# Folding a norm into the first FFN chunks, and loading the mLSTM maxima as repeated rows

### What does this kernel compute?

```python
def rmsnorm(x, g):
    x32 = x.astype(F32)
    y = x32 * lax.rsqrt(jnp.mean(x32 * x32, axis=-1, keepdims=True) + EPS)
    return (y * g.astype(F32)).astype(x.dtype)

def modulate(xn, shift, scale):
    return xn * (1 + scale) + shift

def swiglu(h, w_g, w_u, w_d):
    return (jax.nn.silu(h @ w_g) * (h @ w_u)) @ w_d
...
    # in mlstm_scan
    d_log = jnp.where(mask, cum[..., :, None] - cum[..., None, :] + ig[..., None, :], -jnp.inf)
    inter_log = cum + m_prev[..., None]
    m_row = jnp.maximum(inter_log, jnp.max(d_log, axis=-1))
    s = jnp.exp(d_log - m_row[..., None]) * jnp.einsum('bhnld,bhnsd->bhnls', q, k)
    w_int = jnp.exp(inter_log - m_row)
...
    # in reference
        h = modulate(rmsnorm(x, norm_ffn_g[l]), sh2, sc2)
        if l % 2 == 0:
            x = x + g2 * swiglu(h, ffn_w_gate[i], ffn_w_up[i], ffn_w_down[i])
```

### What was edited?

Scan: the maxima (`mx`) are stored to DRAM at the end of the side phase. In the scan SP loads them for each unit with every row repeated over 128 partitions, into a ring of four, POOL adds the mask in place, and ACT takes the exponential from there. PE has no maxima products any more. The order of its work is changed: the transposes of unit u+1 stand between the two output products of unit u, and the scores of unit u+1 between unit u's outputs and its state updates. The updates write banks of their own.

FFN: the norm phase is gone. Its loads, scaling and splitting are in the FFN's first product phase, where the first two chunks are written out by token group: both chunks for group 0, then for group 1, then for group 2. The loop takes the other 20 chunks. The load of the modulation weights shares its memory with x and starts after the splitting.

```diff
@@ -684,6 +684,10 @@
                     sp.dma_start(bs[:, :], io["sgu_b"][l].rearrange("g a -> a g")).then_inc(wsl, 16)
                 for j in range(NPIECE + (1 if ctx_out else 0)):
                     piece(j)
+                sp.wait_ge(stk, 1)
+                for d in range(2):
+                    sp.dma_start(S["mx_d"][4 * d:4 * d + 4, :], mx[32 * d:32 * d + 4, :]).then_inc(mxs, 16)
+                sp.wait_ge(mxs, 32)
 
             @block.gpsimd
             def _(pool):
...
+        g_q, g_mx = ph.sem("masked_q_ready"), ph.sem("max_rows_masked")
+        RING = 4
+        mxr = ph.sb("max_rows", [P, RING, NH, P])
+        mld = [ph.sem(f"max_rows_loaded{s}") for s in range(RING)]
...
             @block.tensor
             def _(pe):
-                for u in range(U):
+
+                def turn(u):
                     d, n, t = unit(u)
-
                     if u >= 1:
                         pe.wait_ge(a_kdt, u)
                         pe.wait_ge(v_kw, u)
+                    if u >= 2:
+                        pe.wait_ge(v_st, u - 1)
                     nc.tensor.transpose(ps[:, KT, 0:P], kd[:, d, t], c("ident"))
                     for j in range(2):
-                        x = nc.tensor.transpose(ps[:, TR, (j + 1) * P:(j + 2) * P], FM[:, mk[j], t], c("ident"))
+                        x = nc.tensor.transpose(ps[:, TR, j * P:(j + 1) * P], FM[:, mk[j], t], c("ident"))
                     x.then_inc(pe_tr, 1)
 
-                    if u >= 1:
-                        pe.wait_ge(a_ex, u)
-                    nc.tensor.matmul(ps[:, MB, :].rearrange("p (h t) -> p h t", t=P), c("ident"),
-                                     c("negF" if d == 0 else "negB").unsqueeze(1).to_broadcast([P, NH, P]), start=True, stop=False, skip_group_check=True)
-                    for h in range(NH):
-                        x = nc.tensor.matmul(ps[:, MB, h * P:(h + 1) * P], sel8[32 * d:32 * d + 4, 4 * d + h, :], mx[32 * d:32 * d + 4, t],
-                                             start=False, stop=(h == NH - 1), skip_group_check=True)
-                    x.then_inc(pe_mb, 1)
+                def mlstm_scores(u):
+                    d, n, t = unit(u)
                     if u >= 1:
                         pe.wait_ge(v_w, u)
                     pe.wait_ge(g_q, u + 1)
@@ -1004,15 +1006,27 @@
                         x = nc.tensor.matmul(ps[:, SM, j * 256:(j + 1) * 256], FM[:, mk[j], t],
                                              qm[:, d, 2 * j:2 * j + 2, :].rearrange("p a b -> p (a b)"), start=True, stop=True)
                     x.then_inc(pe_sm, 1)
+
+                def gla_scores(u):
+                    d, n, t = unit(u)
                     if u >= 1:
-                        pe.wait_ge(v_st, u)
-                    else:
-                        pe.wait_ge(v_init, 1)
+                        pe.wait_ge(v_sg, u)
+                    pe.wait_ge(g_q, u + 1)
                     nc.tensor.matmul(ps[:, SG, :], kd[:, d, t], qg[:, d, :, :].rearrange("p a b -> p (a b)"),
                                      start=True, stop=True).then_inc(pe_sg, 1)
+
+                turn(0)
+                mlstm_scores(0)
+                gla_scores(0)
+                for u in range(U):
+                    d, n, t = unit(u)
+                    following = u + 1 < U
+                    pe.wait_ge(v_init, 1)
                     if u >= 1:
                         pe.wait_ge(v_og, u)
                         pe.wait_ge(v_om, u)
+                    if u >= 2:
+                        pe.wait_ge(v_st, u - 1)
                     nc.tensor.matmul(ps[:, OG, 0:256], qd[:, d, t], Sp[:, d, :], start=True, stop=False, skip_group_check=True)
                     for j in range(2):
                         nc.tensor.matmul(ps[:, OC, j * 130:(j + 1) * 130], FM[:, mq[j], t], Sm[:, d, j, :], start=True, stop=True)
@@ -1021,17 +1035,23 @@
                         x = nc.tensor.matmul(ps[:, OG, h * HD:(h + 1) * HD], sg[:, d, h, :], TM[:, n, h * HD:(h + 1) * HD],
                                              start=False, stop=(h == NH - 1), skip_group_check=True)
                     x.then_inc(pe_og, 1)
+                    if following:
+                        turn(u + 1)
                     pe.wait_ge(v_w, u + 1)
                     for h in range(NH):
                         x = nc.tensor.matmul(ps[:, OI, h * 65:(h + 1) * 65], ex[:, d, h, :], vx[:, n, h, :], start=True, stop=True)
                     x.then_inc(pe_om, 1)
-
-                    pe.wait_ge(a_kdt, u + 1)
-                    pe.wait_ge(v_og, u + 1)
-                    nc.tensor.matmul(ps[:, OG, 256:512], kdt[:, d, :], TM[:, n, 0:256], start=True, stop=True)
+                    if following:
+                        mlstm_scores(u + 1)
+                        gla_scores(u + 1)
+
+                    if u >= 1:
+                        pe.wait_ge(v_st, u)
+                    pe.wait_ge(a_kdt, u + 2 if following else u + 1)
+                    nc.tensor.matmul(ps[:, KT, 256:512], kdt[:, d, :], TM[:, n, 0:256], start=True, stop=True)
                     pe.wait_ge(v_kw, u + 1)
                     for j in range(2):
-                        x = nc.tensor.matmul(ps[:, SG, j * 130:(j + 1) * 130], kw[:, d, 2 * j:2 * j + 2, :].rearrange("p a b -> p (a b)"),
+                        x = nc.tensor.matmul(ps[:, UM, j * 130:(j + 1) * 130], kw[:, d, 2 * j:2 * j + 2, :].rearrange("p a b -> p (a b)"),
                                              vx[:, n, 2 * j:2 * j + 2, :].rearrange("p a b -> p (a b)"), start=True, stop=True)
                     x.then_inc(pe_u, 1)
 
@@ -1043,17 +1063,23 @@
                         act.wait_ge(pe_u, u - 1)
                     act.wait_ge(pe_tr, u + 1)
                     nc.scalar.copy(kdt[:, d, :], ps[:, KT, 0:P]).then_inc(a_kdt, 1)
-                    act.wait_ge(pe_mb, u + 1)
+                    act.wait_ge(g_mx, u + 1)
                     for h in range(NH):
-                        x = nc.scalar.activation(ex[:, d, h, :], ps[:, MB, h * P:(h + 1) * P], ACT.Exp,
+                        x = nc.scalar.activation(ex[:, d, h, :], mxr[:, u % RING, h, :], ACT.Exp,
                                                  bias=tg[:, n, 0, d, h:h + 1], scale=-1.0)
                     x.then_inc(a_ex, 1)
 
-            if l == 1:
-                @block.sync
-                def _(sp):
+            @block.sync
+            def _(sp):
+                if l == 1:
                     with nc.allow_non_contiguous_dma(reason="a column set as a vector"):
                         sp.dma_start(cols(S["g2_d"]), S["mod"][:, 1, 40:48, 0]).then_inc(filled, 16)
+                for u in range(U):
+                    d, n, t = unit(u)
+                    if u >= RING:
+                        sp.wait_ge(a_ex, u - RING + 1)
+                    sp.dma_start(mxr[:, u % RING, :, :], S["mx_d"][4 * d:4 * d + 4, t].unsqueeze(0).to_broadcast([P, NH, P])).then_inc(mld[u % RING], 16)
+                if l == 1:
                     sp.wait_ge(filled, 16)
 
             @block.gpsimd
...
+                    pool.wait_ge(mld[u % RING], 16 * (u // RING + 1))
+                    nc.gpsimd.tensor_tensor(mxr[:, u % RING, :, :], mxr[:, u % RING, :, :],
+                                            c("negF" if d == 0 else "negB").unsqueeze(1).to_broadcast([P, NH, P]), ALU.add).then_inc(g_mx, 1)
...
                     dve.wait_ge(pe_u, u + 1)
-                    nc.vector.scalar_tensor_tensor(out=dsg[:, :], in0=ps[:, OG, 256:512], scalar=em[:, d, 2, n:n + 1], in1=c("blockg"),
+                    nc.vector.scalar_tensor_tensor(out=dsg[:, :], in0=ps[:, KT, 256:512], scalar=em[:, d, 2, n:n + 1], in1=c("blockg"),
                                                    op0=ALU.mult, op1=ALU.mult)
-                    nc.vector.tensor_tensor(dsm[:, :, :], ps[:, SG, 0:260].rearrange("p (a b) -> p a b", b=130),
+                    nc.vector.tensor_tensor(dsm[:, :, :], ps[:, UM, 0:260].rearrange("p (a b) -> p a b", b=130),
...
-def phase_norm_split(nc, S, name, xT, hh, hl, l, which, groups):
...
+        FIRST = [(g, s) for g in range(len(GROUPS)) for s in range(2)]
...
+                def load_x(g):
+                    t0, n = GROUPS[g]
+                    sp.dma_start(xT[:, :, t0:t0 + n], S["xT_d"][:, :, t0:t0 + n]).then_inc(xl[g], 16)
+
+                load_x(0)
+                for s in range(2):
+                    for kind in range(2):
+                        sp.dma_start(wst[:, s, kind, :, :], srcs[kind][:, :, s * P:(s + 1) * P]).then_inc(wl[s], 16)
+                    load_x(s + 1)
+                sp.wait_ge(h_lo, KD * len(GROUPS))
+                sp.wait_ge(ada_mm, 1)
+                sp.dma_start(ada_w.rearrange("p k n -> p (k n)"), io["ada_packed"][1, 0]).then_inc(ada_ld, 16)
+                with sp.Fori(1, NC // 2) as i:
                     for s in range(2):
                         sp.wait_ge(split, i * 2 + (s + 1))
                         for kind in range(2):
```

(134 more changed lines are left out.)

### What did one profiled run look like?

One profiled execution on the slowest core, in us unless ns is written; L12 is line 12 of the kernel. 1 busy time (PEld: TensorE's weight loads), 2 busy tenths in 40 slices (PEclk: granted clock), 3 DMA queues, 4 the chain that ended last, 5 costly groups with the idle time before them and its releaser, 6 DMA issues. The chain is left out here.

```text
span 5300.3 us, 62249 instructions
## 1 busy us (share of the span) xinstructions
PE 4911.6 (93%) x23448; PEld 4002.3 (76%) x23449; DVE 2886.4 (54%) x2935; ACT 2189.5 (41%) x2253; POOL 296.0 (6%) x303
## 2 busy tenths in 40 slices
PE   6998896999999899897799999999999999999994
PEld 5876665888888678576688888888888888888883
DVE  4367643111133356674764549984696454558476
ACT  3242322111132233313654438773675343446364
POOL 1002210000000010122000000000000000000001
PEclk8998997999999899898899999999999999999996
DMA  5320354222255442104775559995797555569576
GB/s 201 111 85 8 114 189 129 99 96 88 75 191 184 147 141 88 35 1 150 311 286 180 202 192 361 379 354 192 272 378 276 188 200 190 191 231 342 185 285 247
DMA packets 253712, 1003.56 MB, mean 189 GB/s; under 512 B 31840, under 2 KB 96672, under 8 KB 169248
## 3 DMA queue, kind: packets, MB, share of 16 engines
q1 hardware_dynamic: 239152, 945.70, 49.2%
q0 software_dynamic: 10992, 40.90, 2.1%
q10 hardware_dynamic: 3456, 15.47, 0.7%
HBM read 948.77 MB, written 53.22 MB: 189 GB/s over the span
## 5 line engine op out<-in xcount | busy, mean ns | idle before, releaser
L1997 PE MATMUL ps<-moe_gate_up_hi,moe_xh 128*128 128x512 f32 x2464 | 961.8, 390 | 4.4 <-DVE moe_gate_up_lo L2173 4.4
L2173 DVE TENSOR_TENSOR moe_gate_up_lo<-moe_wst,moe_gate_up_hi 128x2048 fp32r<-128x2048 f32 x424 | 952.4, 2285 | 16.6 <-ACT moe_gate_up_hi L2080 16.6
L1997 PE MATMUL ps<-moe_gate_up_hi,moe_xl 128*128 128x512 f32 x2464 | 960.9, 390 | 0.0
L1997 PE MATMUL ps<-moe_gate_up_lo,moe_xh 128*128 128x512 f32 x2464 | 958.9, 389 | 0.0
L2080 ACT CAST moe_gate_up_hi<-moe_wst 128x2048 fp32r<-128x2048 f32 x424 | 791.0, 1920 | 9.7 <-issue 7.0
L2276 DVE TENSOR_TENSOR moe_down_lo<-moe_wst,moe_down_hi 128x2048 fp32r<-128x2048 f32 x210 | 480.2, 2290 | 158.9 <-ACT moe_down_hi L2118 158.2
L2282 DVE TENSOR_TENSOR norm<-moe_sil,ps 128x512 f32<-128x512 f32 x210 | 143.6, 684 | 743.5 <-ACT moe_sil L2124 743.5
L1997 PEld LDWEIGHTS ps<-moe_gate_up_hi,moe_xh 128*128 128x128 f32 x2464 | 462.8, 188 | 101.3 <-DVE moe_gate_up_lo L2173 6.3
L1997 PEld LDWEIGHTS ps<-moe_gate_up_hi,moe_xl 128*128 128x128 f32 x2464 | 462.7, 188 | 96.2
L1997 PEld LDWEIGHTS ps<-moe_gate_up_lo,moe_xh 128*128 128x128 f32 x2464 | 462.8, 188 | 95.4
L2124 ACT ACTIVATE moe_sil<-ps 128x512 f32<-128x512 f32 x210 | 125.9, 600 | 984.2 <-PE ps L1997 984.0
(11 more groups left out here) (385 smaller groups left out, 7600.1 us busy)
## 6 DMA issues: line engine op xcount, KB each, us to landing
moe_wst<-in_moe_packed SPq DMA_DIRECT2D x634, 1024.0 KB, 6.8
proj_w_raw<-in_w_in_packed SPq DMA_DIRECT2D x122, 512.0 KB, 3.4
down_wst<-in_ffn_w_down SPq DMA_DIRECT2D x66, 512.0 KB, 3.6
up_ada_w<-in_ada_packed SPq DMA_DIRECT2D x12, 2048.0 KB, 8.3
ys_d<-moe_y POOLq DMA_DIRECT2D x15, 1024.0 KB, 4.5
tail_ada_w<-in_ada_packed SPq DMA_DIRECT2D x7, 2048.0 KB, 9.8
a_d<-up_a ACTq DMA_DIRECT2D x22, 640.0 KB, 3.0
FM<-in_w_out_packed SPq DMA_DIRECT2D x27, 512.0 KB, 3.9
```

The lines of the kernel that those rows point to most:

```text
L1997: x = nc.tensor.matmul(ps[:, 2 * (q % 2) + i, :], xx[:, k, t], w[:, q % 2, k, :], start=(k == 0 and j == 0), stop=(k == KD - 1 and j == 2))
L2173: nc.vector.tensor_tensor(gul[:, q % 2, k, :], wst[:, slot(n), :].rearrange("p (k n) -> p k n", k=4), guh[:, q % 2, k, :].bitcast(F32), AL ...
```

### How fast was the old version?

| | |
|---|---|
| time, median of 3 runs | 5304.72 us (5299.55 to 5308.38) |
| the profiled execution's own time | 5301.93 us |
| its span | 5300.3 us |
| busy, share of the span | PE 93%, DVE 54%, ACT 41%, POOL 6% |
| scan, layer 0, 480 to 520 us | PE 39.52, DVE 29.96, ACT 7.05, POOL 9.36 us busy; granted PE clock 1.00 |
| scan, layer 1, 2260 to 2300 us | PE 39.52, DVE 29.78, ACT 7.05, POOL 10.92 us busy; granted PE clock 1.00 |
| norm and start of the FFN, 820 to 900 us | PE 54.50, DVE 24.01, ACT 16.68 us busy; granted PE clock 0.81 |

### Did it help?

The edit cost 2.3% of the run time.

The changed kernel takes 5427.16 us (median of 4 runs, 5425.88 to 5430.06) against 5303.45 us before (median of 4). The ratio is 1.0233, with a 95% interval of 1.0219 to 1.0248: 124 us slower. The spans of the two profiled executions, 5424.2 and 5300.3 us, differ by 123.9 us.

The account below looks back on a forecast made before the run. Both places were taken as bound by an order of work, not an engine's total. 5304.7 us, plus 16 in the scans, less 20 in the FFN, gave about 5300 us, 8 times in 10 between 5281 and 5324.

Parts of the forecast that it names:

- the loop: Scan: next unit's scores before this unit's updates tie PE and DVE together, about 8.75 us; a unit gets 0.4 us longer.
- the clock: Scan: if PE's granted clock falls to about 0.8, 1.2 us more per unit, about 5350 us; any slower result 0.27.
- POOL's added work costs nothing: Scan: the added POOL work is ahead of need; no time was charged for it.
- the loads of the maxima are ahead of need: Scan: the store and loads of the maxima are ready before they are needed; no time was charged.
- the FFN: FFN start: PE idle 49.66 us; 12 to 15 us of work done early, rest 8 us earlier, less 2: 20 saved.

### Why was the prediction wrong?

The prediction was 5300 us in a range of 5281 to 5324, with 20 us gained in the FFN and 16 us lost in the scans. Measured were 5427.16 us.

**The main cause.** The change took about 2 us of products per scan unit off PE. PE then waited for DVE in every unit, up to 3.9 us in one piece, and its clock, 1.00 before, fell to its lower level again and again: 0.76 to 0.79 over the scans. That slow clock is the largest of the three parts of the scans' loss. Six matmuls per unit put into that idle time, with results that nobody reads, made the changed kernel 64 us faster (5427.16 to 5362.73 us). The units whose scores ran slow (1.67 to 2.02 us for 1.08) went from 35 of 40 to 12. The Trainium skill, "TensorE: Matmul & The Clock Gate", section "HAM oscillation — how this bites in real kernels", describes a kernel whose PE pauses once in each round of its loop and starts every round at the lower clock. The trace agrees in the main: behind 3.88 us of idle time the first output products took 1.87 us for 1.10 us of work in one unit and 1.27 in the next, so not every round starts at the lower level, but nearly every one falls to it within its outputs and scores.

**The unit, step by step.** In the first half of a scan most units took 8.31 us before, and 12.4 us after (mean of 11 intervals, 11.34 to 13.06). With six matmuls per unit added to the changed kernel a unit took 9.70 at full clock, and with five added and the mask addition gone 8.75. So the 4.1 us are 2.7 for the clock (12.4 - 9.70), 0.95 for what POOL's mask addition does to DVE (9.70 - 8.75), and 0.44 for the rest of the change, the new order above all (8.75 - 8.31). Over both scans the same steps are 65.6, 49.9 and 25.2 us of the 140.7 (465.6, 400.1, 350.1, 325.0). There the second also has a part of the clock in it, since some units with matmuls added still ran at the lower level, and the third has the late first loads. The split also depends on what is put right first: with the mask addition gone and no matmuls added the scans took 406.0 us, so by that way the mask addition costs 59.6 us and the clock 55.9. The two are nearly equal then.

**Right: the loop.** The prediction said that the next unit's scores ahead of this unit's updates make a loop through PE and DVE of about 8.75 us, and that PE's 2.04 us would turn into idle time. With five matmuls added in the idle time and the mask addition gone, at full clock, the unit took 8.75 us. The new order by itself was priced rightly, with two small misses that cancel, which is luck: PE's part of the loop measured 4.97 us where the forecast had 5.09, and DVE's 3.78 where it had 3.65, with its update of `Sg` at 0.72 us instead of 0.49 beside POOL's masked query.

**Wrong: the clock.** This is the step that failed. The forecast left the clock at 1.00 and named its fall as the strongest way to a slower time, at 0.8 and 1.2 us per unit. It came to 0.76 to 0.79 and cost 2.7 us per unit: what was taken for the exception happened, and its price was less than half. The 1.2 us are about what a mean clock of 0.8 adds to 5.1 us of PE's work. The trace shows the loss gathered in one place instead. The lower level lies on the outputs and scores behind the idle gap (1.87, 1.81 and 2.02 us for 1.10, 1.06 and 1.13 in one unit), all of it in the loop that DVE waits for, while part of the work at full clock (the products with `Sp` and `Sm`, 0.59 and 0.61 us) runs beside DVE's updates, where a fast clock gains nothing.

**Wrong: POOL's added work costs nothing.** The forecast called it ahead of need. It is ahead, but the mask addition runs beside DVE's state updates, which are on the loop, and one of these then takes 1.37 us instead of 0.43. Another takes 0.72 instead of 0.49, but not through the mask addition: with that gone it still took 0.72 in 29 of 40 units, beside POOL's masked queries, which the kernel before had too, but never beside these updates. The Trainium skill, "GPSIMD Engine Reference", section "8. Key points", says that GpSimd shares its SBUF interfaces with VectorE and contends with DVE instructions that have two SBUF inputs. The trace agrees for the addition of `Sm` and `dsm`, both in SBUF; the two updates that read PSUM kept their 0.48 and 0.42 us within 0.01 in all 40 units, though POOL was busy beside them in 34. But the scaling of `Sm` (0.42 us at 534.87 us), whose inputs are in SBUF too, kept its time in 26 units beside POOL's masked queries, so not every overlap is paid for. With the mask addition gone PE's idle time was 2.9 us instead of 3.9.

**Wrong: the loads of the maxima are ahead of need.** They are, but for the first one in layer 1, which landed 13 us after its issue, behind a 4 KB store of single elements. The first interval of that scan took 18.4 us against 10.4 in layer 0, 8 us more, once. That the store held the load was not tested.

**Right: the FFN.** 20 us were forecast. The changed kernel's trace has 21.3 us less in that stretch, and with the FFN part alone the kernel took 5284.09 us against 5302.86, 18.8 us less. The way was the one forecast: the second token group's products began 34.0 us after the first load of x was issued, where PE's very first product had begun after 44.3, with both chunks of the first group already done. That is 10 us earlier where 8 were forecast.

**Still open.** With the state updates ahead of the next scores again the changed kernel took 5329.94 us, 97 us less, and the clock was still 0.74 to 0.87; with the mask addition gone too it was 0.78 to 0.87. So undoing the new order gives back far more than the 0.44 us per unit that it costs at full clock, and how much of that is the clock is open. Why the clock falls in either order is known only so far: PE idles behind DVE in both, and added matmuls, the one thing that brought it back, were tried in the new order only. No run put the maxima products back on PE. Whether the clock would hold if POOL left DVE's updates wholly alone, its masked queries included, was not tried.

### What carries over to other kernels?

Work taken off PE is worth something only if what PE then waits for gets shorter too. Here DVE's part of the loop stayed, and the added matmuls suggest that the products which looked wasteful had kept the clock up. Before PE is relieved in a loop with another engine, work out how long it will idle in one piece per round, and price the work right behind that gap at half clock. Work moved to GpSimd may be ready in time and still cost, where it runs beside DVE instructions on the critical loop that read both inputs from SBUF.

### What was not expected of the hardware?

- 240 added matmuls (six in each of 40 units, 2.71 us for the six) made the kernel 64 us faster.
- DVE instructions of 256 or 260 elements took up to almost four times as long beside POOL: 1.37 us for 0.43, 1.14 for 0.48, and with the state updates first a TENSOR_SCALAR with a single tensor input 1.13 and 1.35 for 0.35. Those that read PSUM kept their times, and one with both inputs in SBUF mostly kept its 0.42.
- A 4 KB store of single elements took 10.9 us to land, and a 256 KB load issued right behind it 13 us where 3.3 was usual.
